# Two token products in one, the key side solved ahead of V, and the output projection behind the last state steps

## The diff under test

A is now the array's operand of the token products, and B and K lie side by side in one tile of three rounds, so that one product of 128 columns a chunk and head gives both sides (G); L as a step of its own is gone. The products with R for the own tokens are a step of their own (R). BX is as before, with the masked R-B product behind it. L is applied to BX and accumulated onto the transposed K in PSUM (TK, now a matmul with the identity, then LB); the sum is copied once and multiplied by V (KV); for the own tokens LB's other part is added to the masked R-K product (rke). LV, its copy and BL are gone. The lists of the four engines are new. The projection's products run in another order, the last pair but one of heads at the end, and 74 of them stand behind single steps of the last round: 6 behind BX and behind each of PS0 to PS5, 4 behind PS6, 28 behind Y. The low part of that pair of heads (`zl`) moves ahead of S2 of the last round.

```diff
--- before.py
+++ after.py
-        mt.append((s == f).astype(np.float32) - ((s // (2 * b) == f // (2 * b)) & (s // b % 2 == 1) & (f // b % 2 == 0)))
-    e1 = (s == f).astype(np.float32) - ((s // 2 == f // 2) & (s < f))
-    base = np.concatenate([ident, np.ones((P, P)), same_head, s < f, s <= f, e1, s == f] + mt + [-(s < f).astype(np.float32)], 1).astype(np.float32)
+        mt.append((s == f).astype(np.float32) - ((s // (2 * b) == f // (2 * b)) & (s // b % 2 == 0) & (f // b % 2 == 1)))
+    e1 = (s == f).astype(np.float32) - ((s // 2 == f // 2) & (s > f))
+    base = np.concatenate([ident, np.ones((P, P)), same_head, s > f, s <= f, e1, s == f] + mt + [-(s > f).astype(np.float32)], 1).astype(np.float32)
...
-        Bc = keep(s_b, "Bc", [P, 2, HALF])
-        Kc = keep(s_b, "Kc", [P, 2, HALF])
+        BKc = keep(s_b, "BKc", [P, 2, 3, HALF])
+        Bc, Kc = BKc[:, 0, :, :], BKc[:, 1, :, :]
...
-        Btk, RBm, RKm = (RBt[:, 0:8, :], RBt[:, 12:20, :]), RBt[:, 8:12, :], (RBt[:, 20:24, :], RBt[:, 24:28, :])
+        Btk, RBm, RKm = (RBt[:, 0:8, :], RBt[:, 8:16, :]), RBt[:, 16:20, :], (RBt[:, 20:24, :], RBt[:, 24:28, :])
...
-        WO_BEFORE_TURN = 40
+
+        WO_BEHIND = {"BX": 6, "PS0": 6, "PS1": 6, "PS2": 6, "PS3": 6, "PS4": 6, "PS5": 6, "PS6": 4, "Y": 28}
...
                     pool.wait_ge(kp_r, j + 1)
                     pool.wait_ge(end_r, j + 1)
-                    if j >= 2:
-                        pool.wait_ge(tk_f, j - 1)
-                        pool.wait_ge(l_full, j - 1)
-                    pool.tensor_tensor(Kc[:, a, :], T5[a][:], T3[:], ALU.mult).then_inc(kb_r, 1)
+                    if j >= 3:
+                        pool.wait_ge(g_full, j - 2)
+                        pool.wait_ge(tk_f, j - 2)
+                        if a == 0:
+                            pool.wait_ge(l_full, hp - 1)
+                    pool.tensor_tensor(Kc[:, j % 3, :], T5[a][:], T3[:], ALU.mult).then_inc(kb_r, 1)
...
 
-            def to_tokens(bank, a, j, own):
+            def flat(t):
+
+                return t.rearrange("p a b -> p (a b)")
+
+            def pairs(j):
 
                 for q_ in range(4):
                     for i, u in HALVES:
                         c8 = 2 * q_ + u
-                        at = AC_AT + j % 3 * HALF + c8 * C
-                        if own and q_ >= 2:
-                            o = upper(bank, i, q_ - 2)
-                            x_ = behind(RA[HH[i], :], RC_AT + j // 2 % 2 * NA + (c8 - 4) * C, at)
-                            ins = mm(o[HH[u]], a[HH[i], tok(c8)], x_, True)
-                        else:
-                            ins = mm(upper(bank, i, None)[HH[u], NA + q_ * C:NA + q_ * C + C], a[HH[i], tok(c8)],
-                                     RA[HH[i], at:at + C], True)
+                        o = banks(BK_A, 2)[HH[u], i * HALF:i * HALF + HALF].rearrange("p (k t) -> p k t", k=2)[:, :, q_ * C:q_ * C + C]
+                        at = j % 3 * HALF + c8 * C
+                        both_ = behind(BKc[HH[i]].rearrange("p k a t -> p (k a t)"), at, 3 * HALF + at)
+                        ins = mm(o, ac_of(j)[HH[i], tok(c8)], both_, True)
+                return ins
+
+            def own_pairs(j, hp):
+
+                for k, w in enumerate((Bc, Kc)):
+                    for q_ in range(2):
+                        for i, u in HALVES:
+                            c8 = 4 + 2 * q_ + u
+                            at = i * HALF + k * OWN + q_ * C
+                            ins = mm(banks(BK_T, 2)[HH[u], at:at + C], w[HH[i], j % 3, tok(c8)], r_of(hp)[HH[i], tok(c8 - 4)], True)
                 return ins
...
                 if e == "G":
-
                     pe.wait_ge(bb_r, j + 1)
+                    pe.wait_ge(kb_r, j + 1)
                     pe.wait_ge(ac_r, j + 1)
                     wait_free(e, j)
-                    if a:
-                        pe.wait_ge(rc_r, hp + 1)
-                    to_tokens(BK_A, Bc[:, a, :], j, a).then_inc(g_full, 1)
-                elif e == "L":
+                    pairs(j).then_inc(g_full, 1)
+                elif e == "R":
+                    pe.wait_ge(bb_r, j + 1)
                     pe.wait_ge(kb_r, j + 1)
-                    pe.wait_ge(ac_r, j + 1)
-                    if a:
-                        pe.wait_ge(rc_r, hp + 1)
+                    pe.wait_ge(rc_r, hp + 1)
                     wait_free(e, j)
-                    to_tokens(BK_T, Kc[:, a, :], j, a).then_inc(l_full, 1)
+                    own_pairs(j, hp).then_inc(l_full, 1)
...
-                    transposed(flat_x, Kc[:, a, :]).then_inc(tk_f, 1)
+                    for q_ in range(4):
+                        ins = mm(flat_x[:, q_ * P:(q_ + 1) * P], Kc[:, j % 3, q_ * P:(q_ + 1) * P], ident, q_ % 2 == 0)
+                    ins.then_inc(tk_f, 1)
...
-                elif e == "LV":
-                    pe.wait_ge(l_ready, j + 1)
-                    pe.wait_ge(tv_r, j + 1)
-                    wait_free(e, j)
-                    straight(T_, lambda c: Lc[a][:, c, :], lambda c: Vtk[a][:, c, :]).then_inc(lv_f, 1)
...
                                 w = Xf[a][hh, 4 * i + q_, :]
+                                t, at = banks(BK_T, 2)[hh], i * HALF + q_ * C
                                 if a and q_ >= 2:
-                                    ins = mm(upper(BK_T, i, q_ - 2)[hh], w,
-                                             behind(RBt[hh].rearrange("p a b -> p (a b)"), (8 + 2 * i + q_ - 2) * C,
-                                                    (12 + 4 * i + q_) * C), True)
+                                    ins = mm(behind(t, at, i * HALF + NA + (q_ - 2) * C), w,
+                                             behind(flat(RBt[hh]), (8 + 4 * i + q_) * C, (14 + 2 * i + q_) * C), True)
                                 else:
-                                    ins = mm(upper(BK_T, i, None)[hh, NA + q_ * C:NA + q_ * C + C], w, Btk[a][hh, 4 * i + q_, :], True)
+                                    ins = mm(t[:, at:at + C], w, Btk[a][hh, 4 * i + q_, :], True)
...
-                    to_heads(Q_, lambda i, q_: Ktk[a][:, slot(i, q_), :], lambda i, q_: Vtk[a][:, slot(i, q_), :])
-                elif e == "BL":
+                    to_heads(Q_, lambda i, q_: Ktk[a][:, slot(i, q_), :], lambda i, q_: Vtk[a][:, slot(i, q_), :]).then_inc(q_f, 1)
+                elif e == "LB":
+                    pe.wait_ge(tk_f, j + 1)
                     pe.wait_ge(bx_r, j + 1)
-                    pe.wait_ge(lv_r, j + 1)
-                    to_heads(Q_, lambda i, q_: BXs[:, 6 * i + 2 + q_, :], lambda i, q_: LVs[a][:, slot(i, q_), :], False).then_inc(q_f, 1)
+                    pe.wait_ge(l_ready, j + 1)
+                    for q_ in range(4):
+                        for i in range(2):
+                            for hh in HH:
+                                w, at = Lc[j % 3][hh, 4 * i + q_, :], (2 * q_ + i) * C
+                                if a and q_ >= 2:
+                                    ins = mm(behind(flat_x[hh], at, at + NA), w, behind(flat(BXs[hh]), (6 * i + q_) * C, (6 * i + 2 + q_) * C), False)
+                                else:
+                                    ins = mm(flat_x[hh, at:at + C], w, BXs[hh, 6 * i + q_, :], False)
+                    ins.then_inc(lv_f, 1)
...
+            WO_ORDER = ([(t, kt, p_) for t in range(KT) for kt in range(KT - 2) for p_ in range(3)]
+                        + [(t, KT - 2, p_) for t in range(KT) for p_ in range(3)])
             projected = 0
 
             def project(count):
 
                 nonlocal projected
-                if projected == 0:
-                    pe.wait_ge(z_ready, KT - 1)
-                    pe.wait_ge(pb_r, NR)
-                    pe.wait_ge(tv_r, NR)
-                    pe.wait_ge(rb_r, NHP)
-                    pe.wait_ge(rkm_r, NHP)
-                    pe.wait_ge(wr[(NR - 1) % 2], level(NR - 1, LEVELS - 1))
-                for i in range(projected, min(projected + count, KT * (KT - 1) * 3)):
-                    t, kt, p_ = i // (3 * (KT - 1)), i // 3 % (KT - 1), i % 3
-                    if i % (3 * (KT - 1)) == 0:
+                for i in range(projected, min(projected + count, len(WO_ORDER))):
+                    t, kt, p_ = WO_ORDER[i]
+                    if i == 0:
+                        pe.wait_ge(z_ready, KT - 2)
+                        pe.wait_ge(tv_r, NR)
+                        pe.wait_ge(rb_r, NHP)
+                        pe.wait_ge(wr[(NR - 1) % 2], level(NR - 1, LEVELS - 1))
+                    if (t, kt, p_) == (KT // 2, 0, 0):
+                        pe.wait_ge(pb_r, NR)
+                        pe.wait_ge(rkm_r, NHP)
+                    if (kt, p_) == (0, 0):
                         wait_split(pe, t)
+                    if (t, kt, p_) == (0, KT - 2, 0):
+                        pe.wait_ge(z_ready, KT - 1)
                     w_out(t, kt, p_)
                     projected += 1
...
-                    if j == NR - 1 and e == "yt":
```

(121 more changed lines are left out.)

1 line of the change is left out of this document (removed), and 87 rows, old and new, of tables (FREED, FREED_ENDS, ORDER).

## The computation

```python
def wkv7_scan(r, decay, k, v, a, b):
    """S_t = S_{t-1} diag(decay_t) + (S_{t-1} a_t) b_t^T + v_t k_t^T ;  y_t = S_t r_t"""
    def step(S, inp):
        r_t, w_t, k_t, v_t, a_t, b_t = inp
        sa = jnp.einsum('bhvk,bhk->bhv', S, a_t)
        S = S * w_t[:, :, None, :] + sa[..., None] * b_t[:, :, None, :] + v_t[..., None] * k_t[:, :, None, :]
        y = jnp.einsum('bhvk,bhk->bhv', S, r_t)
        return S, y
...
    y = (y + bonus.reshape(Bsz, T, C)).astype(x.dtype)
    return (y * g) @ w_o, v_first
```

## Where the time went without the edit

| | |
|---|---|
| three runs | 1150.26, 1151.93, 1235.14 us; median 1151.93 us |
| the profiled execution | 1156.95 us; span of its slowest core 1155.2 us |
| busy share of the span | PE 87%, PEld 75%, DVE 56%, ACT 47%, POOL 25% |
| instructions on PE | 14546 matmuls, 14546 weight loads |
| the recurrence, from about 300 to 700 us | PE is busy for 38.6 to 41.2 us of each 50 between 350 and 600 us, and for 32.5 us between 650 and 700 us |

### Profiler output for the unedited kernel

How to read it: one execution, slowest core, us unless ns; L and a number is a source line. 1 busy time by engine, 2 the same in 40 slices (tenths; PEclk the granted TensorE clock), 3 DMA queues, 4 the chain that set the end, 5 groups by cost and what they waited for, 6 DMA issues and landing times.

```text
span 1155.2 us, 33246 instructions; the slowest of 8 cores (1135.0 to 1155.2 us)
## 1 busy us (share of the span) xinstructions
PE 1007.1 (87%) x14546; PEld 871.2 (75%) x14546; DVE 648.7 (56%) x999; ACT 548.7 (47%) x1044; POOL 287.6 (25%) x297
## 2 busy tenths in 40 slices
PE   4999999997678787877878767899999989799997
PEld 2847777876566676666666647799999989589997
DVE  4682114122567787785876552756666574646554
ACT  3143335322476676775766450444444443445553
POOL 0000111112245545444453230233223221200000
PEclk8999999999689999998988977999999999899999
DMA  8413434511310211213114032155555542357992
GB/s 259 146 55 128 161 148 146 178 50 55 84 49 31 77 36 45 50 30 76 40 40 156 4 111 90 37 182 184 181 184 183 182 147 96 124 183 232 328 334 73
DMA packets 45039, 141.41 MB, mean 122 GB/s; under 512 B 4768, under 2 KB 6944, under 8 KB 44896
## 3 DMA queue, kind: packets, MB, share of 16 engines
q1 hardware_dynamic: 39360, 119.29, 32.8%
q0 software_dynamic: 5392, 19.89, 4.4%
q10 hardware_dynamic: 144, 0.11, 0.0%
HBM read 121.97 MB, written 17.30 MB: 121 GB/s over the span
## 4 chain that ended last, share of the span: by engine, by line
PE 66%; issue 14%; DVE 7%; POOL 6%; ACT 5%; DMA 1%; DVEq 0%; POOLq 0%; ACTq 0%
PE ps L777 64%; POOL SP L726 3%; PE ps L938 2%; POOL XT L720 1%; DMA h<-xT 1%; DVE Wc L1970 1%; DVE y L2104 1%; POOL Kc L716 1%; DVE xn L2125 1%; POOL T L695 1%; ACT XT L1556 1%; DVE X L1966 1%; ACT XT L1559 1%; DVE T L2018 1%; ACT T L1620 0%
## 5 line engine op out<-in xcount | busy, mean ns | idle before, releaser
L1659 ACT ACTIVATE cwh<-ring 128x1024 fp32r<-128x1024 f32 x108 | 112.3, 1055 | 104.8 <-PE ps L777 104.6
L777 PE MATMUL ps<-xhl,cwh 128*128 128x256 f32 x768 | 141.7, 286 | 2.6 <-POOL xhl L754 1.4
L2067 DVE TENSOR_TENSOR cwl<-ring,cwh 128x1024 fp32r<-128x1024 f32 x86 | 104.5, 1232 | 57.6 <-ACT cwh L1659 54.7
L777 PEld LDWEIGHTS ps<-xhl,cwh 128*128 128x128 f32 x768 | 119.9, 192 | 5.0 <-DVE xhl L2122 2.4
L777 PE MATMUL ps<-xhl,cwl 128*128 128x256 f32 x384 | 108.8, 283 | 0.0
L726 POOL TENSOR_SCALAR SP<-S,pend 128x64 f32<-128x64 f32 x112 | 61.3, 548 | 122.8 <-DVE S L1983 104.9
L1831 DVE TENSOR_TENSOR wl<-wst,wh 128x1024 fp32r<-128x1024 f32 x16 | 21.8, 1360 | 117.8 <-ACT wh L1442 114.9
L761 POOL TENSOR_TENSOR cwl<-ring,cwh 128x1024 fp32r<-128x1024 f32 x22 | 52.9, 2406 | 127.1 <-ACT cwh L1659 127.1
L777 PE MATMUL ps<-xh,wh 128*128 128x512 f32 x256 | 81.4, 399 | 0.0
L777 PE MATMUL ps<-xl,wh 128*128 128x512 f32 x256 | 79.1, 390 | 0.0
L777 PE MATMUL ps<-xh,wl 128*128 128x512 f32 x256 | 79.0, 390 | 0.0
(11 more groups left out here) (265 smaller groups left out, 2395.5 us busy)
## 6 DMA issues: line engine op xcount, KB each, us to landing
ring<-wt SPq DMA_DIRECT2D x134, 512.0 KB, 4.8
wst<-wt SPq DMA_DIRECT2D x26, 512.0 KB, 3.9
craw<-wt SPq DMA_DIRECT2D x26, 512.0 KB, 6.2
kv_scratch<-ost POOLq DMA_DIRECT2D x16, 512.0 KB, 3.1
wa_scratch<-ost POOLq DMA_DIRECT2D x16, 512.0 KB, 3.1
T<-wa_scratch SPq DMA_DIRECT2D x16, 256.0 KB, 5.2
vin<-kv_scratch SPq DMA_DIRECT2D x16, 256.0 KB, 3.2
T_b<-wa_scratch SPq DMA_DIRECT2D x16, 256.0 KB, 3.3
```

The costliest lines, as they stand in the source:

```text
L777: return pe.matmul(o, a, b, start=start, stop=stop, skip_group_check=True)
L1659: act.activation(c_hi_tile(n), loaded_tile(n), ACT.Copy).then_inc(cw_hi, 1)
L2067: dve.tensor_tensor(c_lo_tile(n), loaded_tile(n), c_hi_tile(n).bitcast(F32), ALU.subtract).then_inc(cw_lo, 1)
```

## Expected

It took a recurrence round as bounded by a mix of TensorE's work and waits between steps, with no engine full. 1152 less 6.5 (recurrence) less 8 (end) gave 1138 us, range 1120 to 1152 us.

## Measured

Change in run time: -0.73%.

The changed kernel takes 1143.22 us, the kernel before 1151.1 us (medians of six executions each). The ratio is 0.9927, with a 95% interval from 0.9905 to 0.9948: 8 us faster, a change that is real and under 2%. The profiled execution of the changed kernel took 1141.5 us, its slowest core 1139.7 us.

A forecast was written before the change was run, and what follows sets the result against it.

The forecast's parts named there:

- The end: Last state steps to the projection: products fill gaps and run under the output's norm; about 8 us less.
- Its terms: At the recurrence's end: last yt about 5 us earlier, 4 us for fewer products behind it, less some lengthening of state steps.
- 34 fewer products: Projection products no longer left behind the last yt, credited with 4 us.
- slower state steps: In the last round, six projection products need 0.72 us against a gap of 0.47 us, lengthening the state steps somewhat.
- The recurrence: All 16 rounds: less TensorE time, half of it showing, gives 6 to 7 us; 6.5 us in the sum.
- The step that failed: In each recurrence round, TensorE has an estimated 0.8 us less time after LV goes and new work is added.
- LB replaces BL product for product: In each recurrence round, LB's products take the place of BL's one for one, with no saving or cost credited.
- The other assumption: In the recurrence, half of the 0.8 us of TensorE time freed per round shows, since gaps take the rest.
- The other side: K's longer chain, some 1.7 us, enters all 16 rounds: 27 us back, 1171 us; slower by over 2% had 0.06.

## Looking back

### Why the prediction held in its range, and which of its two terms was wrong

The prediction took two terms off the time before: 6.5 us for the recurrence and 8 us for its end. 8 us came, all at the end, and none in the recurrence. So the forecast of 1138 us was 5 us too fast. The range held the measured 1143.2 us because it reached up to the time before, not because both terms were right.

**The end: right, and it is the main cause.** The prediction gave 8 us to the end of the recurrence: products of the projection fill the gaps between the last state steps, and the output's norm is computed under others. With this part of the change put alone into the kernel before, it took 1142.5 us against 1149.99 us, ratio 0.9931 (0.9904 to 0.9958), and the whole change has 0.9927. With this part taken out of the changed kernel, the ratio to the kernel before was 1.0 (0.9978 to 1.0023). So the measured gain is the projection's new place, all of it. From the last copy of BX to the start of the projection's last product the traces have 45.5 us before and 37.6 us after, 7.9 us less (medians over the cores).

**Its terms.** The prediction let the last transposes of the output come 5 us earlier, counted 34 fewer products behind them for 4 us, and took off a little for slower state steps. The fewer products were worth 4.1 us (19.9 to 15.8 us from these transposes to the projection's last product). The transposes themselves came 3.7 us earlier: the way from the last state to them shrank by 8.5 us (15.3 to 6.8 us), and the stretch from the last copy of BX to the last state grew by 4.8 us (10.3 to 15.1 us). Most of that growth isn't the products between the steps: with the projection's part alone it is 0.5 us, and the transposes come 4.9 us earlier, as forecast. With the new recurrence alone it is 3.3 us, because K now goes through LB, a copy and KV before the first state step. The two add up to 3.8 us; where the last 1.0 us comes from stays open.

What the prediction had not said is the clock. In the kernel before, TensorE was busy for 6.7 of 14 us among the last state steps and was granted 0.62 there, then 0.50 (1.2 GHz), so that 23 of the 40 products ahead of the transposes came 0.21 us behind the one before, and only later ones 0.12 us. That is why the 40 took 0.18 us each. In the changed kernel the clock was 1.00 (2.4 GHz) from the first state step on, and the products came 0.12 us apart. The filled gaps did this: among the state steps the clock was 1.00 also with the projection's part alone, and 0.60 with the new recurrence alone. The gain does not hang on it, though. With the projection's part alone the clock fell to 0.50 again behind the state steps, and the whole gain was there all the same.

**The recurrence: wrong, 6.5 us were promised and none came.** The step that failed is the estimate that a round has 0.8 us less TensorE time. It has 0.15 us more (34.5 to 34.8 us in a pair of rounds), and with only the recurrence changed the kernel took 1149.38 us against 1149.99 us. The table has the sums of the distances from each matmul's start to the next one's, each counted with at most 0.2 us, in a pair of rounds in the middle of the recurrence, medians over the cores. What a step's row has in it is its work and up to 0.2 us of a wait behind it.

| step, us in a pair of rounds | before | after |
|---|---|---|
| LV | 2.11 | gone |
| BL, then LB | 1.49 | 2.27 |
| token products (G and L, then G and R) | 3.09 | 2.69 |
| transpose of K | 1.14 | 2.14 |
| PB | 1.00 | 1.51 |
| BX | 2.36 | 2.63 |
| inverse (W and U steps) | 11.69 | 12.29 |
| all of TensorE | 34.5 | 34.8 |
| matmul instructions | 1258 | 1170 |

88 instructions are gone and the time is not. Per round, the prediction gave LV 1.5 us, let LB cost what BL had cost, and allowed 0.7 us for the new transposes of K and the step R. Against these figures:

- LV was worth 1.05 us, 0.45 us less.
- LB costs 0.39 us more than BL. "LB replaces BL product for product" is true by count and not by time.
- The transposes of K cost 0.50 us more and the token products, R among them, 0.20 us less. That is 0.30 us, well within the 0.7 us allowed. With these terms as measured 0.36 us a round would still have gone.
- PB, BX and the inverse, which the prediction put at no change and which have as many instructions as before, take 0.69 us more. This is the largest of the misses. (The steps not named here take some 0.2 us less.) The clock isn't the cause, it was 1.00 after against 0.98 before between 400 and 600 us (medians over the cores). What did change is the order of the lists, and with it what stands beside each step. For PB the rows show it: in one of the two rounds its last instruction is now followed by a wait for the copy of K (0.2 us is counted), and in the other it stands right behind two products of 512 columns, and its first instructions are held up by 0.1 and 0.2 us. For BX and the inverse nothing was traced further, and no kernel with the old order of these steps was run.

Why LB costs more than BL is plain from the kernel. LB has the placement of LV: weights, input and result lie on the same half of the partitions, so that only two of the array's four quarters of 64x64 work. BL's products went from each half to both. The rows of the kernel before show what that is worth (start, us, then what); PB (BXs,Atk) and BL (LVs,BXs), which use all four quarters, and LV (Vtk,Lc), which uses two, have 32 instructions each. The row behind PB begins 0.51 us after it, the row behind LV 0.98 us after it:

```profile
470.50 0.69 PE L777 MATMUL ps<-BXs,Atk 64*64 64x64 f32 x32
471.01 0.65 PE L777 MATMUL ps<-LVs,BXs 64*64 64x64 f32 x32
...
475.38 1.15 PE L777 MATMUL ps<-Vtk,Lc 64*64 64x64 f32 x32
476.36 0.28 PE L777 MATMUL ps<-S,PBs 64*64 64x64 f32 x4
```

And in the kernel after, the transposes of K in their new form and LB behind them, whose 30 instructions take 1.18 us to the next row:

```profile
447.88 1.16 PE L784 MATMUL ps<-cb,BKc 128*128 128x128 f32 x8
449.10 1.45 PE L784 MATMUL ps<-BXs,Lc 64*64 64x64 f32 x30
450.28 0.27 PE L784 MATMUL ps<-X,Mh 64*64 64x64 f32 x2
```

The Trainium skill, "TensorEngine Tiling (Array Packing)", section "Key Properties", says that tiles work independently of each other and can run in parallel. The rows agree: 33 ns from start to start on two quarters (2.11 us over 64), 16 ns on four (PB before, 1.00 us over 64). The full matmul with the identity, needed to add LB onto K, has 8 instructions and takes 1.07 us a round where the transpose had 4 and 0.57 us.

Both LV's price and that of two quarters against four were in the trace of the kernel before. The prediction took LV's busy time (14.7 us in ten rounds) from the slowest core. A busy time has the pipeline's depth behind each run of matmuls in it: on that core LV's start-to-start time is 1.29 us a round and not 1.47 us. And on that core 128 of LV's 320 instructions ran at the low clock; on the five cores where none did it is 1.06 us.

**The other assumption, that half of freed TensorE time would show, was not put to a clean test.** It fits the one kernel that freed some. Where TensorE's time in a pair did fall, by 2.2 us with a good part of LB, of the transposes of V and of other products left out, the pairs came 1.4 us closer and the median core ended 13.6 us sooner, though the slowest core's ratio to the kernel before (0.9888, 0.9831 to 0.9944) can't be told from that of the whole change. Where VectorE was relieved by 1.4 us a pair instead, with the output's norm computed in part, the pairs stayed 44.8 us apart. Where VectorE's longest wait, 2.8 us in a pair of rounds, was taken away with the step behind it, it came back at the next one. Where three quarters of LV were left out of the kernel before, TensorE's time fell by only 0.2 us a pair at a lower clock, so that kernel says nothing on this. The best reading is that the recurrence did not gain because TensorE's time did not fall, and not because VectorE was full. One kernel does not tell the freed time from the shorter way to the next step, and what loop of waits sets the 44.8 us stays open.

**The other side.** The strongest way to a slower kernel was that K's copy, now behind BX and LB, would enter each round. It entered once, at the end, where nothing overlaps it. With the new recurrence alone it is 3.3 us more until the last state, of which 2.6 us come back on the way to the last transposes (15.3 to 12.7 us). In the middle the two rounds of a pair moved apart (about 19 and 26 us from one to the next instead of 22 and 22), with the pair's interval as before, 44.8 us.

### What to carry to other kernels

- Two small matmuls with the same count and shape can differ by two in time, if one set stays on its half of the partitions and the other crosses. Count quarters of the array, and read start-to-start distances on a core at full clock, not busy times or mean lengths, before crediting a rewrite.
- New lists move the time of steps that nobody changed. Here the steps with the same instructions as before took 0.69 us a round more, which is more than the rewrite itself saved (0.36 us).
- A chain of short dependent steps at the end of a stage left TensorE idle here, and its clock was low (0.62, then 0.50). Independent products from the next stage, 46 of them behind single steps, cost the chain 0.5 us, and the clock among the steps was 1.00. Behind the steps it stayed at 1.00 in the whole change, and fell again with the projection's part alone.
- Undo each half of a combined change by itself. Here the half with most of the code had a ratio of 1.0, and the short one had all of the gain.

### What the runs showed of the hardware that had not been expected

- Leaving work out can go with a lower clock. With three quarters of one product left out in the kernel before, core 0 was granted 0.92 instead of 0.99 in the middle of the recurrence (medians of the cores 0.94 and 0.98), TensorE's time in a pair fell by 0.2 us and not by 1.3, and the kernel was not faster (ratio 1.003, from 1.0003 to 1.0057).
- Some steps of VectorE stretch while GpSimd works. In the changed kernel a step on 128x4 elements took 0.86 us and one on 128x256 took 1.45 us, while GpSimd's 128x512 steps ran. In the kernel before these two took 0.17 and 0.43 us, and no GpSimd step ran beside either in any round between 400 and 620 us. It isn't so for all steps: one on 128x512 (T from T and two columns) took 0.55 us in the changed kernel with GpSimd busy beside it. On core 0 of the changed kernel:

```profile
468.52 1.27 POOL L727 TENSOR_TENSOR XT<-Mh,cb 128x512 f32<-128x512 f32 x1 [5.29 <-DVE Mh L1964]
468.96 0.86 DVE L2048 TENSOR_SCALAR yst<-yst 128x4 f32<-128x4 f32 x1
469.76 1.26 POOL L698 TENSOR_TENSOR T_b<-T,T_b 128x512 f32<-128x512 f32 x1
469.86 1.45 DVE L2051 TENSOR_TENSOR ysb<-ysb,yst 128x256 f32<-128x256 f32 x1
```

The Trainium skill, "GPSIMD Engine Reference", section "Specifications", says that GpSimd shares its SBUF interfaces with VectorE, with contention when a VectorE step has two SBUF inputs or runs in a mode of two ports. The second pair of rows agrees, where the step reads ysb and yst from SBUF. The step on 128x4 reads one tensor; whether it runs in a mode of two ports no row shows. The sum of VectorE's steps in a pair of rounds rose from 38.8 to 41.3 us by the change, of which the one new step has 0.4 us. The rest is the same steps with other lengths: five kinds of them grew by 4.4 us together, the two of the rows above among them, and three shrank by 2.4 us where the new lists lay them beside other GpSimd steps than before. That this is the cause of each was not tested.
